# One chunked delta-rule scan with its state products moved between the inverse levels of the next step, and predicated copies for level masks

**Profile.** The page is one execution under the profiler, slowest core; times in us unless marked ns, Lnnn a source line. Parts: engine busy times, 40 slices in busy tenths (PEclk is TensorE's granted clock), DMA queues, the critical chain, the costliest instruction groups (busy, mean ns, idle before and its releaser), DMA issues.

```text
span 3119.6 us, 42718 instructions
## 1 busy us (share of the span) xinstructions
PE 2942.4 (94%) x17568; PEld 2320.2 (74%) x17568; DVE 1597.0 (51%) x2578; ACT 1069.0 (34%) x1673; POOL 19.6 (1%) x57
## 2 busy tenths in 40 slices
PE   8989999898999979999999888899999999998898
PEld 6668876756887758888445886688877888666898
DVE  4444478544546853243597775533336333314654
ACT  1433367243335742222303332421224222222433
POOL 0000000000000000000000000000000000000000
PEclk9999999999999989999999999999999999989999
DMA  6657689456678942222211102322222222120452
GB/s 220 236 203 293 261 333 355 151 214 237 250 288 307 355 175 94 95 95 101 90 66 68 56 2 111 132 94 95 100 75 95 94 95 95 67 81 27 160 179 95
DMA packets 69110, 478.90 MB, mean 154 GB/s; under 512 B 7376, under 2 KB 10832, under 8 KB 11728
## 3 DMA queue, kind: packets, MB, share of 16 engines
q1 hardware_dynamic: 67616, 473.16, 40.9%
q10 hardware_dynamic: 1328, 3.41, 0.3%
HBM read 475.49 MB, written 1.05 MB: 153 GB/s over the span
## 4 chain that ended last, share of the span: by engine, by line
PE 78%; DVE 6%; PEld 5%; ACT 4%; DMA 3%; issue 2%; PEldq 2%; DVEq 0%; ACTq 0%; SPq 0%
PE ps L613 19%; PE ps L614 19%; PE ps L615 19%; PE ps L605 8%; PEld ps L605 5%; PE ps L1681 1%; PE ps L1972 1%; PE ps L2282 1%; PE ps L2275 1%; PE ps L1696 1%; PE ps L921 1%; PE ps L2059 1%; ACT w_hi L626 1%; DMA ring<-in_ada 1%; PE ps L1753 1%
## 5 line engine op out<-in xcount | busy, mean ns | idle before, releaser
L634 DVE TENSOR_TENSOR w_lo<-ring,w_hi 128x1024 fp32r<-128x1024 f32 x560 | 680.0, 1223 | 703.4 <-ACT w_hi L626 697.9
L626 ACT ACTIVATE w_hi<-ring 128x1024 fp32r<-128x1024 f32 x560 | 591.0, 1060 | 899.9 <-PE ps L615 758.5
L613 PE MATMUL ps<-x_hi,w_hi 128*128 128x512 f32 (+1 forms) x1472 | 540.1, 367 | 24.7 <-DVE x_lo L1043 12.0
L614 PE MATMUL ps<-x_lo,w_hi 128*128 128x512 f32 (+1 forms) x1472 | 538.5, 366 | 0.0
L615 PE MATMUL ps<-x_hi,w_lo 128*128 128x512 f32 (+1 forms) x1472 | 538.1, 366 | 0.0
L613 PEld LDWEIGHTS ps<-x_hi,w_hi 128*128 128x128 f32 x1472 | 280.0, 190 | 72.5 <-issue 25.2
L615 PEld LDWEIGHTS ps<-x_hi,w_lo 128*128 128x128 f32 x1472 | 280.0, 190 | 44.5
L614 PEld LDWEIGHTS ps<-x_lo,w_hi 128*128 128x128 f32 x1472 | 280.1, 190 | 43.7
L605 PE MATMUL ps<-HM,ring 128*128 128x256 f32 (+1 forms) x864 | 267.2, 472 | 8.7 <-ACT HM L1032 6.3
L613 PE MATMUL ps<-h_hi,w_hi 128*128 128x512 f32 (+1 forms) x704 | 255.2, 362 | 0.0
L614 PE MATMUL ps<-h_lo,w_hi 128*128 128x512 f32 (+1 forms) x704 | 255.2, 362 | 0.0
(11 more groups left out here) (422 smaller groups left out, 4058.0 us busy)
## 6 DMA issues: line engine op xcount, KB each, us to landing
ring<-in_moe_up SPq DMA_DIRECT2D x128, 1024.0 KB, 5.6
ring<-in_ff_up SPq DMA_DIRECT2D x88, 1024.0 KB, 4.8
ring<-in_ada SPq DMA_DIRECT2D x72, 1024.0 KB, 5.0
ring<-in_moe_down SPq DMA_DIRECT2D x64, 1024.0 KB, 5.6
ring<-in_ff_down SPq DMA_DIRECT2D x44, 1024.0 KB, 4.7
ring<-in_w_in SPq DMA_DIRECT2D x14, 1024.0 KB, 5.8
ring<-in_even_in SPq DMA_DIRECT2D x10, 1024.0 KB, 4.8
ring<-in_w_o SPq DMA_DIRECT2D x8, 1024.0 KB, 7.9
```

The lines of the kernel that those rows point to most:

```text
L613: pe.matmul(dst, hi, xh, start=start, stop=False, skip_group_check=True)
L614: pe.matmul(dst, hi, xl, start=False, stop=False, skip_group_check=True)
L626: act.activation(w_hi[:, j % HALVES, :], ring[:, u % SLOTS, (j % 2) * D:(j % 2 + 1) * D], ACT.Copy)\
L634: dve.tensor_tensor(w_lo[:, j % HALVES, :], ring[:, u % SLOTS, (j % 2) * D:(j % 2 + 1) * D], w_hi[:, j % HALVES, :].bitcast(F32), ALU.subt ...
```

**Timings so far.**

- time, median of 3: 3111.32 us
- the profiled execution's own time: 3121.41 us
- span of its trace: 3119.6 us
- TensorE (PE) busy: 2942.4 us, 94%
- its weight loads (PEld) busy: 2320.2 us, 74%
- VectorE (DVE) busy: 1597.0 us, 51%
- ScalarE (ACT) busy: 1069.0 us, 34%
- mean granted TensorE clock: 0.975 of full
- chain that ended last: PE 78%, DVE 6%, PEld 5%, ACT 4%, DMA 3%, issue 2%

**Task.**

```python
a = jnp.eye(C, dtype=f32) + m            # m: strict lower part of (k_beta k^T) * decay
u = lax.linalg.triangular_solve(a, v_beta, left_side=True, lower=True, unit_diagonal=True)
w = lax.linalg.triangular_solve(a, k_beta * jnp.exp(gcum)[..., None],
                                left_side=True, lower=True, unit_diagonal=True)
attn_intra = jnp.where(tril, jnp.einsum('nbhik,nbhjk->nbhij', qc, kc) * decay, 0.0)

def step(S, inp):
    q_i, u_i, w_i, at_i, gc_i, gl_i, kt_i = inp
    v_new = u_i - w_i @ S
    o = (q_i * jnp.exp(gc_i)[..., None]) @ S + at_i @ v_new
    S = S * jnp.exp(gl_i)[..., None, None] + jnp.swapaxes(kt_i, -1, -2) @ v_new
    return S, o

S, o = lax.scan(step, state0.astype(f32), (qc, u, w, attn_intra, gcum, g_last, k_tail))
```

**Change tried.** The scan of step i now issues its state products (V, KV, outputs, kS) between the levels of the inverse of step i + 1 or i, the Gram matrix, decay, steps matrix and level 0 of step i + 1 between the levels of step i, and double or triple buffers carry them across. The new values overwrite R (RV). The steps matrix is negated by the gate (Bn = -Bb) and zeroed outside the triangle by a floor in the decay (cut), so the separate products with the triangle go. The level masks, their copies and subtractions go too: Y reads the whole steps matrix, and a predicated copy takes from Z only the entries of that level into X, which starts as the identity. The sums of state from the query and the intra-chunk part collect in one PSUM bank. The list of semaphore names follows the new order; it is left out here, as are longer runs of removed lines, which the functions above show.

```diff
         assert s.at <= 12 * 2 * (T + GCONV - 1)
         big = [Y[:].rearrange("p a b -> p (a b)"), HM[:].rearrange("p a b -> p (a b)")]
         half = (pair_end - pair_at) // 2
+        more_at = tail_at + 2 * P + 96 + 96 + 32 + 32
+        half_more = (AREA - more_at) // 2
         def per_direction(d):
             a, b = Space(0, 4096, big[d]), Space(pair_at + d * half, pair_at + (d + 1) * half)
...
+            c = Space(more_at + d * half_more, more_at + (d + 1) * half_more)
+            got = {n: a.take(GH, P) for n in ("XT", "AT", "RV", "Ks")}
+            got.update({"MT": [a.take(GH, P) for _ in range(2)], "X": [a.take(2, GH, 64) for _ in range(2)]})
+            got.update({"DEC": [b.take(GH, P) for _ in range(2)]})
+            got.update({"Qs": [b.take(GH, P) for _ in range(2)] + [row[:, d, :].rearrange("p (h k) -> p h k", h=GH)]})
+            got.update({"SG": c.take(GH, P), "cut": c.take(P)})
+            got["Yv"] = (Space(tail_at).take(GH, 64), tmp[:, 1, T:].rearrange("p (h k) -> p h k", h=GH))[d]
             return got
         DN = [per_direction(0), per_direction(1)]
...
         decays_flat, grown_flat, minus_flat = s.take(96), s.take(96), s.take(32)
         decays, grown = [x.rearrange("p (a d t h) -> p a d t h", a=3, d=2, t=4) for x in (decays_flat, grown_flat)]
         minus = minus_flat.rearrange("p (d t h) -> p d t h", d=2, t=4)
+        Bn = s.take(4, 8)
+        level_bits = cons[:, COL_LEVELS:COL_LEVELS + 2 * (LEVELS - 1) * 64].bitcast(mybir.dt.int32)\
+            .rearrange("p (s l k) -> p s l k", s=2, l=LEVELS - 1)
...
                 link(dve.scalar_tensor_tensor(neg, neg, 2.0 / (2 * i + 1), x, ALU.add, ALU.mult))
             link(dve.scalar_tensor_tensor(e, neg, 2.0, e, ALU.add, ALU.mult))
             link(dve.tensor_scalar(AB[:, :, 8:16], AB[:, :, 8:16], 1.0, None, ALU.add))
-            dve.reciprocal(Bb, AB[:, :, 8:16])
+            link(dve.reciprocal(Bb, AB[:, :, 8:16]))
+            dve.tensor_scalar(Bn, Bb, -1.0, None, ALU.mult)
             link(dve.tensor_tensor(Gg, m, e, ALU.add))
             dve.scalar_tensor_tensor(Gg, Gg, -1.0, outer(gp[:, 0, 32:40], 4), ALU.mult, ALU.mult)\
...
             st = enter(pe, n)
             g = sites[n][0] // MOD_GROUP
-            def four(bank, left, right, mark):
+            def four(bank, left, right, mark=None, start=True, bank_open=False):
                 for h in range(GH):
...
+                    ins = pe.matmul(ps[:, bank, HEADS[h]], left(h), right(h), start=h == 0 if bank_open else start, stop=not bank_open,
+                                    skip_group_check=True)
...
             def key(i, d):
                 return lambda h: QKV[:, GH + h, tile(ORDER[d][i])]
...
+            def summed_gates(i, d):
+                four(4 * d + 2, lambda h: DN[d]["SG"][:, h, :], lambda h: con(f"tri{d}"), f"GC{i}.{d}")
+            def gram(i, d):
+                four(4 * d, key(i, d), key(i, d), f"KK{i}.{d}")
+            def turned(i, d):
+                blocks(4 * d + 2, 0, lambda h, r: DN[d]["MT"][i % 2][r, h, r], lambda h, r: ident[r, r])\
+                    .then_inc(pe_done, st.one("pe", f"T{i}.{d}"))
+            def values(i, d):
+                m = DN[d]
+                if i:
+                    pe.wait_ge(dve_done, st.v("dve", f"R{i}.{d}"))
+                pe.wait_ge(act_done, st.v("act", f"F{i}.{d}"))
+                pe.wait_ge(dve_done, st.v("dve", f"at{i}.{d}"))
+                right = (lambda h: m["RV"][:, h, :]) if i else (lambda h: rowV[:, ORDER[d][0], h, :])
+                four(4 * d, lambda h: m["XT"][:, h, :], right, f"V{i}.{d}")
+            def from_state(i, d, mark=None):
+                m = DN[d]
+                pe.wait_ge(dve_done, st.v("dve", f"q{i}.{d}"))
+                four(4 * d + 2, lambda h: m["Qs"][i % 3][:, h, :], lambda h: St[:, d, HEADS[h]], mark, bank_open=True)
+            def outputs(i, d):
+                m = DN[d]
+                four(4 * d + 2, lambda h: m["AT"][:, h, :], lambda h: m["RV"][:, h, :], f"O{i}.{d}", start=i == 0)
             for d in range(2):
-                decay(0, d)
+                pe.wait_ge(dve_done, st.v("dve", f"inp0.{d}"))
+                summed_gates(0, d)
             for d in range(2):
-                four(4 * d + 3, key(0, d), key(0, d), f"KK0.{d}")
+                gram(0, d)
             pe.wait_ge(mod_cond, sites[n][2])
             modulation_product(pe, site_banks[n], g)
+            for d in range(2):
+                pe.wait_ge(dve_done, st.v("dve", f"mt0.{d}"))
+                turned(0, d)
+            modulation_turn(pe, site_banks[n], g)
             for i in range(4):
...
+                last = i == 3
                 for j in range(1, LEVELS):
                     for d in range(2):
-                        m = DN[d]
+                        m, slot = DN[d], 1 - d
                         pe.wait_ge(dve_done, st.v("dve", f"X{i}.{j - 1}.{d}"))
                         if j < LEVELS - 1:
-                            ins = blocks(4 * d + 3, 0, lambda h: m[f"ET{j % 2}"][:, h, :], lambda h: m["X"][:, 0, h, :])
+                            ins = blocks(4 * d + 3, 0, lambda h, r: m["MT"][i % 2][r, h, r], lambda h, r: m["X"][i % 2][r, slot, h, :])
                         else:
                             e, l = half_of(d), half_of(1 - d)
-                            ins = across(4 * d + 3, d, 1 - d, lambda h: m["MT"][e, h, l], lambda h: m["X"][e, 0, h, :])
+                            ins = across(4 * d + 3, d, 1 - d, lambda h: m["MT"][i % 2][e, h, l], lambda h: m["X"][i % 2][e, slot, h, :])
                         ins.then_inc(pe_done, st.one("pe", f"Y{i}.{j}.{d}"))
+                    for d in range(2):
+                        if j == 1 and i:
+                            values(i - 1, d)
+                        if j == 2 and i:
+                            pe.wait_ge(act_done, st.v("act", f"vn{i - 1}.{d}"))
+                            four(4 * d, lambda h: DN[d]["Ks"][:, h, :], lambda h: DN[d]["RV"][:, h, :], None if i > 1 else f"KV0.{d}")
+                            if not last:
+                                pe.wait_ge(dve_done, st.v("dve", f"dec{i + 1}.{d}"))
+                            if i > 1:
+                                from_state(i - 1, d, f"KV{i - 1}.{d}")
+                        if j == 4 and i:
+                            pe.wait_ge(dve_done, st.v("dve", f"S{i - 1}.{d}"))
+                            if i % 2:
+                                pe.wait_ge(act_done, st.v("act", f"o{i - 1}.{d}"))
+                            else:
+                                pe.wait_ge(dve_done, st.v("dve", f"o{i - 1}.{d}"))
+                            four(4 * d + 2, key(i, d), lambda h: St[:, d, HEADS[h]], f"kS{i}.{d}")
+                        if j == 5:
+                            if not last:
+                                pe.wait_ge(dve_done, st.v("dve", f"mt{i + 1}.{d}"))
+                            four(4 * d, key(i, d), lambda h: QKV[:, h, tile(ORDER[d][i])], f"KQ{i}.{d}")
+                        if j == 6 and not last:
+                            if i:
+                                pe.wait_ge(dve_done, st.v("dve", f"R{i}.{d}"))
+                            turned(i + 1, d)
+                        elif j == 6:
+                            pe.wait_ge(dve_done, st.v("dve", f"R3.{d}"))
+                            from_state(3, d)
+                    if j == 1 and i == 0:
+                        pe.wait_ge(mod_kept, g + 1)
                     for d in range(2):
                         b, m = 4 * d, DN[d]
                         pe.wait_ge(act_done, st.v("act", f"Y{i}.{j}.{d}"))
...
                         if j < LEVELS - 1:
...
+                            blocks(b + 1, 256 * (1 - d), lambda h, r: m["X"][i % 2][r, d, h, :], lambda h, r: m["Yv"][r, h, :])
+                            ins = blocks(b + 1, 256 * d, lambda h, r: m["Yv"][r, h, :], lambda h, r: m["X"][i % 2][r, d, h, :])
                         else:
                             l = half_of(1 - d)
...
+                            ins = across(b + 1, 1 - d, d, lambda h: m["Yv"][l, h, :], lambda h: m["X"][i % 2][l, d, h, :])
                         ins.then_inc(pe_done, st.one("pe", f"Z{i}.{j}.{d}"))
                     for d in range(2):
...
+                        if j == 1 and not last:
+                            pe.wait_ge(act_done, st.v("act", f"inp{i + 1}.{d}"))
+                            summed_gates(i + 1, d)
+                        if j == 2 and i:
+                            outputs(i - 1, d)
+                        if j == 3 and not last:
+                            if i:
+                                pe.wait_ge(dve_done, st.v("dve", f"S{i - 1}.{d}"))
+                            gram(i + 1, d)
+            for d in range(2):
+                values(3, d)
+            for d in range(2):
+                pe.wait_ge(act_done, st.v("act", f"vn3.{d}"))
+                outputs(3, d)
```

(218 more changed lines are left out.)

181 lines of the change are left out of this document (22 added, 159 removed).

**After the run.** New time over old: 0.9936, so faster.

The kernel after takes 3090.35 us (median of 4, 3087.39 to 3097.60) against 3111.03 us before; the ratio is 0.9936, with a 95% interval of 0.9920 to 0.9953. Timed again beside the last experiments it took 3089.50 us against 3108.44 us (0.9937, 0.9916 to 0.9959).

The account below looks back on a forecast made before the run. TensorE's issue was taken to bound the scan: 1729 + 117 + 7 us of tail gives 1853 against 1882, some 29 us at best, less 4 us for order waits; forecast 3086 us, range 3076 to 3101 us.

Parts of the forecast that it names:

- 0.3 us of hidden wait: In most levels of the inverse in the scan: the state product pairs hide some 0.3 us, giving about 33 us a step.
- TensorE's count of products: In the scan: the change leaves the number of products that TensorE issues as it was.
- flat allowance of 4 us for waits: In the scan: 4 us taken off the gain for order waits in ScalarE and VectorE.
- The gain comes from the scan alone: The whole gain has to come from the scan, one stretch on the critical chain; some 29 us at best.
- 34.3 us by the sum: A scan step: five levels of 3.1 us, a last of about 2, a turn of about 1, eight pairs of 1.98.
- The first step takes 23 us: First step of the scan: with only three pairs of state products it takes about 23 us.
- The stretch ahead of level 1 gets 3 us shorter: Start of the scan: it comes about 3 us earlier, as mask and copy passes go.
- 117 us and a tail of 7 us: The scan's four steps take 117 us in all, then a 7 us tail, ending at 1853 against 1882 us.
- The row at 1882.13 us: End of the scan on the critical chain, read as the state add at 1882.13 us.
- The predicated copy costs about as much as the subtraction: VectorE in the scan: the predicated copy, without a row, was assumed to take about the subtraction's 0.69 us.
- the rival: Levels of the scan: copies near 2.5 us make a level 8 us, four steps 172 us, time near 3136; slower 0.03.
- The remainder of the old step: Between two inverses: over 15 us of V, next KK, outputs, steps matrix, masks and state add in a chain.

**Why the prediction was right.**

The forecast was 3086 us in a range of 3076 to 3101, faster; measured were 3090.35 us. The direction and the place, the scan with TensorE's issue as its new bound, were right. Three steps of the way there were not: it took 0.3 us of hidden wait off the levels, it put the gain down to the order, and it took TensorE's count of products as unchanged. A flat allowance of 4 us for waits, for which no row stood, took up part of what was missed, so that the closeness of the number is in part luck.

**The main cause of the measured outcome** is that the scan, 165.96 us long before, takes 142.91 us, and that two things bring about equal parts of it: lighter VectorE work and the new order of the streams. With the lighter VectorE work alone, in the old order, the scan took 155.51 us; with the new order alone, VectorE's masks and products kept, 154.78 us. Each alone brings 10.5 to 11.2 us, and both together 23.05 us. The new order as it ran includes two smaller things: VectorE's spread of the gates and its copies into the finished inverse go to ScalarE, and two pairs of products with the zero state are not issued. Neither was run by itself. In the kernel after, TensorE is busy for 33.67 of a step's 34.57 us, so TensorE's own issue is what is left to bound it.

- *The gain comes from the scan alone, and TensorE's count of products is unchanged.* The first is right: 23.05 us in the scan, and the rest of the program within the differences that it shows between any two traces. The second is not: 2708 matrix instructions in the scan before and 2676 after. In the kernel before, the first step multiplies its keys and its queries by a state that is still zero; the kernel after leaves these two pairs out. At 1.98 us a pair they are worth up to 4 us, an estimate.
- *A step is what TensorE has to issue: 34.3 us by the sum, 33 us once the pairs hide the waits of the levels.* The sum was right, the hiding was not: the full step from V to V took 34.57 us, the one before it 32.81 us and the last 32.09 us (forecast 33, 31 and 30). A level with one pair took 5.0 to 5.5 us, where 3.1 and 1.98 less 0.3 give 4.8. A wait of 0.25 us for the second direction's copy is left at the ends of levels 4 and 5, and about 0.4 us ahead of V. And the sum holds only with the lighter VectorE work: with VectorE's masks kept in the new order, the full step took 37.65 us and the one before it 37.45.
- *The first step takes 23 us.* It took longer. From its level 1 to the first V passed 26.48 us, where 24 would follow with the next step's first Y. What was missed is again the hidden wait: it was taken off here too, though levels 2 and 4 have no pair that could hide anything. They took 3.15 us each, and the three levels with a pair 5.25 to 5.50 us. The end of the inverse fits the sum, with 4.04 us from level 6 to V against 4 (last level, turn and next Y), though V waits there for ScalarE's copies into the inverse.

TensorE, kernel after, first step: the first products of levels 2, 3 and 4 of one direction (start us, duration us). Level 2 has no pair, level 3 has one:

```profile
1724.92 0.68 PE L2321 MATMUL ps<-Y 64*64 64x64 f32 x16
1728.07 0.68 PE L2321 MATMUL ps<-Y 64*64 64x64 f32 x16
1733.46 0.68 PE L2321 MATMUL ps<-Y 64*64 64x64 f32 x16
```

- *The stretch ahead of level 1 gets 3 us shorter.* It went from 15.00 to 11.69 us.
- *From level 1 to the end of the scan 117 us and a tail of 7 us, so 29 us less at best, of which 4 us are taken off for waits.* Measured were 131.2 us from the first level 1 to the end, 7.2 us more than the sum, with a tail of 5.3 us from the last V; the 4 us took up over half of that. The gain of the scan was 23 us where 25 were forecast. The time confirms it less sharply, with 20.7 us, since two traces differ by several microseconds outside the scan. The row at 1882.13 us that was read as the state add is the addition of the last outputs; as the end of the scan it was read rightly.
- *The predicated copy costs about as much as the subtraction, 0.69 us.* It takes 0.73 us for 128x512 out of PSUM. So the rival falls, a copy of 2.5 us by which every level would take 8 us.
- *The remainder of the old step is a chain of V, KK, outputs, steps matrix, masks and state add between two inverses.* The chain was right, but the prediction put all of its shortening down to the order, and counted VectorE's lighter work only in the stretch ahead of the first level 1. The run with that work alone, in the old order, shows 10.5 us for it. In the kernel before, VectorE was busy for 13.43 of the 13.78 us from the steps matrix of the third step to the subtraction that ends its level 1; with the lighter work this stretch took 11.63 us.

VectorE, kernel before, groups that the change removes, over the whole scan (line, operation, tiles, shapes, count, busy us and mean ns of one, idle before):

```profile
L2441 DVE TENSOR_TENSOR area<-area,cons 128x256 f32<-128x256 f32 x40 | 16.7, 418 | 0.3
L2473 DVE TENSOR_TENSOR area<-Y,cons 64x256 f32<-64x256 f32 x8 | 3.4, 420 | 0.2
L2495 DVE TENSOR_TENSOR Y<-Y,cons 128x512 f32<-128x512 f32 x4 | 2.8, 692 | 0.1
```

and what takes their place in the kernel after:

```profile
L2589 DVE COPY_PREDICATED Y<-cons,ps 128x512 f32<-128x512 int32 x20 | 14.7, 733 | 43.8 <-PE ps L2321 43.8
L2561 DVE COPY_PREDICATED Y<-cons,Y 64x256 f32<-64x256 int32 x8 | 3.5, 436 | 0.1
```

The copy now waits for TensorE (43.8 us of idle time ahead of it in one direction): VectorE has slack where it had little. The Trainium skill, page "VectorE: DVE Perf Modes", section "The TRN2 errata — SBUF-src ops pay a fixed extra latency per instruction", gives (N + 151) / 0.96 ns for a float32 tensor_tensor; the estimate for 512 elements by that page is 691 ns. This case's subtraction of 128x512 agrees with 680 ns, and the copy, an operation of another kind, lies up to 6% above it.

- *The clock.* The prediction did not price it. In the kernel before, TensorE was busy for 1.37 and 1.21 us of two windows of 2 us at level 6, and the granted clock, 1.00 until then, was 0.53 and 0.50 in the next two, in which V and the next KK run, that is at the lower of its two levels, 1.2 GHz:

```profile
1792.00:1794.00 2.00, 1.37 (x35) 1.23 (x31) 1.88 (x5) 0.38 (x1) 0.00 (x0) 1.00 0.00 0
1794.00:1796.00 2.00, 1.21 (x18) 0.93 (x15) 1.97 (x8) 0.97 (x2) 0.00 (x0) 1.00 0.00 0
1796.00:1798.00 2.00, 1.21 (x5) 1.21 (x6) 1.16 (x4) 0.67 (x2) 0.00 (x0) 0.53 0.00 0
1798.00:1800.00 2.00, 2.00 (x12) 2.00 (x11) 0.00 (x0) 1.10 (x4) 0.00 (x0) 0.50 0.03 8
```

The Trainium skill, page "TensorE: Matmul & The Clock Gate", section "What's actually happening", says that half speed is the resting state of the clock and that activity releases it; these rows agree, with 0.50 after the sparse stretch and 1.00 again from 1804 us, after TensorE had been busy throughout from 1798. The steps of the kernel after have 1.00 everywhere.

What the low clock cost can be read from the stretch from V to the next steps matrix, whose chain goes through TensorE and ScalarE alone. In the kernel before it took 5.60, 5.60 and 5.59 us at a granted clock of 0.50; with the lighter VectorE work in the old order, the same products took 3.68, 3.66 and 3.66 us at 1.00. That is 5.8 of the 10.5 us which the lighter work brings by itself; the rest lies outside these stretches, 2.1 us of it in the third step between the steps matrix and the end of level 1, where VectorE has less to do. That the clock stayed up there because the waits ahead of V were shorter is argued, not shown. Filling the waits of the kernel before with products of constants also kept the clock at 1.00 through V and KK, but the kernel took 3113.44 against 3110.63 us: the filling itself delayed V by some 1.5 us, and the clock fell in the next step instead.

**What to carry to other kernels.**

Where two engines hand a chain back and forth, moving work into the other's waits and making the handed-over work lighter brought half of the gain each here while the other was undone: count, for the new order, what every engine has to do between two of its deadlines, not only the one that is to be kept busy. Compare a change of 20 us in 3100 by the length of the stretch that it touches, between the same two events; that repeated here to 0.1 us, while the rest of the program moved by up to 13 us. A clock that drops after a wait adds to what the wait costs, here 1.9 us in each of three steps; with less work behind the wait it stayed up, while idle products put ahead of the next needed one brought the clock back and took the time themselves.

**What the runs showed of the hardware.**

A predicated copy with an int32 mask that is read with a broadcast dimension costs about as much as an ordinary operation of two operands: 727 to 733 ns for 128x512 float32 out of PSUM (the subtraction 680 to 683), and 436 to 444 ns for 64x256 from SBUF (the mask product 420). And the granted clock can stay at 1.00 across waits of over a microsecond: with the lighter VectorE work in the old order TensorE waited 1.32 us ahead of V, after a wait of 0.58 us at level 6, and kept it, where the kernel before, with waits of 0.63 and 1.58 us at the same places, lost it.
